# Norm work spread over ScalarE, VectorE and GpSimd, hT tracked per token block, and residual updates dealt out by chunk

## The chip, the cores and the metric

The kernel runs on the 8 cores of one Trainium2 chip. Each core has its own queues: TensorE (PE, matmuls), VectorE (DVE), ScalarE (ACT), GpSimd (POOL) and the SyncE queue (SP). The time is in device microseconds and is that of the slowest core. Every core works on 1024 tokens of its own plus 128 tokens before them (the halo), and no core waits for another.

## The reference

One decoder layer on x of 8192 x 2048. A vector c gives nine modulation vectors mod[0..8] of 2048 each. The layer is a feed-forward block, a mixer and a second feed-forward block, and all three begin with the same modulated RMS norm.

```python
def rms_norm(x, g):
    y = x * lax.rsqrt(jnp.mean(x * x, axis=-1, keepdims=True) + EPS)
    return y * g
def modulate(h, shift, scale):
    return h * (1 + scale) + shift
def swiglu(h, w_gu, w_down):
    g, u = jnp.split(h @ w_gu, 2, axis=-1)
    return (jax.nn.silu(g) * u) @ w_down
mod = silu(c) @ w_ada + b_ada
h = modulate(rms_norm(x, g_ffn1), mod[0], mod[1])
x = x + 0.5 * mod[2] * swiglu(h, w_ffn1_gu, w_ffn1_down)
h = modulate(rms_norm(x, g_mix), mod[3], mod[4])
u_pool, q, k, v, ga, gb = jnp.split(h @ w_in, split_idx, axis=-1)
y_pool = multiscale_pool(u_pool, pool_mix, pool_scale) @ w_pool_up
y_attn = swa_sink_attention(q, k, v, ...) @ w_attn_up
merged = sigmoid(ga) * y_pool + sigmoid(gb) * y_attn
x = x + mod[5] * (merged @ w_o)
h = modulate(rms_norm(x, g_ffn2), mod[6], mod[7])
x = x + 0.5 * mod[8] * swiglu(h, w_ffn2_gu, w_ffn2_down)
```

The feed-forward width is 5632. Weights come as float32 and are cast to bf16 by the DMA that loads them.

## The kernel before

Everything is kept transposed: a chunk is 128 of the 2048 channels on the partitions, and the tokens run along the free axis. xT holds the residual stream in float32 as 16 chunks of 1152 tokens, hT the normed input of the next block in bf16 in the same shape. TB1 cuts the 1152 tokens into three blocks of 384 (first feed-forward block and q, k, v), TB2 the 1024 own tokens into two blocks of 512 (mixer and second feed-forward block).

A small scheduler writes one program for each engine in the order of the Python code and puts a wait in front of an instruction where a Res (a record of the last writer and of the readers) asks for it. Engines run their programs strictly in order. There is one Res for each chunk of xT (xres) and one for each chunk of hT (hres), whatever tokens an instruction touches; a matmul group over one token block waits for all of hres. DVE, ACT and POOL also wait for their own earlier writes to a Res.

**Weights** go through a ring of slots, each a tile of 1 MB in bf16: six slots in the two feed-forward blocks, four in the mixer. POOL issues all these DMAs, when the slot that a tile needs has been read by PE, so that a weight issue in POOL's program waits for PE and all that stands behind it on POOL waits too.

**norm** (line 367) has two passes. The first squares each chunk on ACT into hT (line 369); PE then sums the squares over the channels with a matmul against ones, block after block into PSUM bank 7 (16 matmuls each), and each sum goes through a square root on ACT (line 363) and a reciprocal on DVE (line 365) into tmpC. The second pass goes chunk by chunk over all tokens: DVE multiplies xT, the channel's gain and tmpC into tmpA or tmpB in turn (line 380), and ACT adds the shift and writes hT (line 384). It runs three times: norm 0 ahead of the first feed-forward block, behind two modulation vectors computed on PE (compute_mod); norm 1 ahead of the mixer, with a barrier of PE, ACT and DVE behind it; norm 2 ahead of the second feed-forward block, with such a barrier ahead of it.

**ffn** (line 388) makes groups of 256 feed-forward channels, 22 of them. A unit of the first kind is two groups of 16 matmuls (gate and up), a Silu on ACT (line 414) and a product on DVE (line 416). A unit of the second kind is two matmuls (down) for a chunk m and a token block, and one DVE instruction that adds the gated result to xT (line 433). The units of group gi's gate and up are interleaved with the down units of group gi-2, so that the last two rounds hold down units alone: 48 each in the first block (16 chunks by three blocks), 32 each in the second.

**mixer**, at its end, has eight steps of stage_gu (gates and merging, 192 matmuls) and stage_down (32 units of two matmuls by w_o, chunk by chunk, two blocks each); stage_down(mp-1) follows stage_gu(mp), and stage_down(7) follows stage_down(6) directly. A counter uc over all units sends every third one to ACT (a copy out of PSUM times the gate, line 809) and POOL (the addition to xT, line 812), and the others to DVE in one instruction (line 816). Seven PSUM banks are used in turn, so PE is at most seven units ahead.

## Time and profile before

| what | value |
|---|---|
| median of 3 runs | 3249.94 us (3244.88 to 3590.92) |
| the profiled execution | 3248.18 us |
| its span, core 7, the slowest of 8 | 3246.5 us |
| spans of the eight cores | 3215.8 to 3246.5 us |
| PE busy | 2782.7 us (86%) |
| DVE busy | 1744.6 us (54%) |
| ACT busy | 432.1 us (13%) |
| POOL busy | 417.3 us (13%) |
| share of the chain that ended last | PE 77%, DVE 9%, DMA 7%, ACT 2%, POOL 2% |

The span runs from the first to the last instruction of the core; the execution's own time is 1.7 us more. The busy shares are averages over stages with different limits: norm 0 ends at about 209 us, the first feed-forward block at about 1349 us, norm 1 at about 1394 us, the mixer at about 2247 us, norm 2 at about 2305 us.

### The profile page before, as it was taken

How to read it: one execution, taken by the hardware profiler on the slowest of the kernel's cores; microseconds unless marked ns; L12 is line 12 of the kernel's file. 1: busy time of each engine (PE TensorE's matmuls, PEld its weight loads, DVE VectorE, ACT ScalarE, POOL GpSimd, SP SyncE). 2: the span in 40 equal slices, each digit the busy share in tenths (PEclk: the TensorE clock that was granted, in tenths of full speed). 3: DMA queues.
4: the chain of work that ended last, by engine and by line, in shares of the span. 5: the costliest groups of instructions: out<-in, count | busy, mean ns of one | idle time of the engine just before them, and what ended most of it. 6: DMA issues, size and time to landing. Idle time of an engine off the chain costs nothing.

```text
span 3246.5 us, 45433 instructions; the slowest of 8 cores (3215.8 to 3246.5 us)
## 1 busy us (share of the span) xinstructions
PE 2782.7 (86%) x16166; PEld 1407.0 (43%) x16166; DVE 1744.6 (54%) x2503; ACT 432.1 (13%) x638; POOL 417.3 (13%) x382
## 2 busy tenths in 40 slices
PE   0157999999999999577588899996699999999997
PEld 0134556666666665234244343342244444444442
DVE  0041556666666667777832334334356666666667
ACT  2030000000000000343211112114300000000000
POOL 1101010011011000003411223324000000000000
PEclk9978999999999999887589999998799999999999
DMA  9959674674675576248987436436145555555532
GB/s 202 142 60 139 82 105 71 99 105 71 86 105 84 73 105 98 33 52 105 145 103 93 69 52 91 66 52 91 27 65 78 79 78 79 78 78 79 78 66 104
DMA packets 427511, 281.45 MB, mean 87 GB/s; under 512 B 15136, under 2 KB 409504, under 8 KB 427040
## 3 DMA queue, kind: packets, MB, share of 16 engines
q0 software_dynamic: 421968, 257.97, 58.5%
q1 hardware_dynamic: 5328, 20.60, 1.8%
q8 instruction: 138, 2.26, 0.3%
q14 instruction: 77, 0.63, 0.1%
HBM read 528.10 MB, written 8.39 MB: 165 GB/s over the span
## 4 chain that ended last, share of the span: by engine, by line
PE 77%; DVE 9%; DMA 7%; issue 2%; ACT 2%; POOL 2%; another core or an unknown queue 0%; DVEq 0%; ACTq 0%; POOLq 0%
PE ps L326 77%; DMA arena<-w_ada 4%; DVE arena L433 2%; DMA arena<-w_ffn_down 2%; DVE arena L660 2%; DVE arena L365 1%; POOL arena L812 1%; DVE arena L380 1%; ACT arena L384 1%; DVE arena L816 1%; DVE arena L720 1%; ACT arena L369 1%; DMA arena<-w_ffn_gu 1%; DVE arena L658 0%
## 5 line engine op out<-in xcount | busy, mean ns | idle before, releaser
L326 PE MATMUL ps<-arena 128*128 128x384 bf16 (+4 forms) x16166 | 2782.7, 331 | 456.1 <-DMA arena<-w_ada 148.8
L326 PEld LDWEIGHTS ps<-arena 128*128 128x128 bf16 (+1 forms) x16166 | 1407.0, 99 | 1831.3 <-issue 682.6
L433 DVE SCALAR_TENSOR_TENSOR arena<-ps,arena 128x384 f32<-128x384 f32 (+1 forms) x1760 | 1125.2, 667 | 113.5 <-PE ps L326 11.5
L416 DVE TENSOR_TENSOR arena<-arena,ps 128x384 bf16<-128x384 f32 (+1 forms) x220 | 133.8, 608 | 720.9 <-PE ps L326 720.9
L414 ACT ACTIVATE arena<-ps 128x384 f32<-128x384 f32 (+1 forms) x220 | 117.3, 533 | 1817.7 <-PE ps L326 1060.3
L271 POOL DMA_DIRECT2D arena<-w_ffn_gu x88 | 100.9, 1149 | 938.5 <-PE ps L326 938.2
L816 DVE SCALAR_TENSOR_TENSOR arena<-ps,arena 128x512 f32<-128x512 f32 x171 | 121.0, 747 | 58.6 <-PE ps L326 34.0
L271 POOL DMA_DIRECT2D arena<-w_ffn_down x44 | 30.7, 697 | 898.6 <-PE ps L326 898.6
L365 DVE RECIPROCAL arena<-arena 128x512 f32<-128x512 f32 (+1 forms) x30 | 90.8, 3025 | 64.6 <-ACT arena L363 64.6
L271 POOL DMA_DIRECT2D arena<-w_ada x72 | 84.0, 1169 | 252.3 <-PE ps L326 251.4
L812 POOL TENSOR_TENSOR arena<-arena 128x512 f32<-128x512 f32 x85 | 106.3, 1268 | 67.5 <-DVE arena L816 64.9
L786 DVE TENSOR_TENSOR arena<-arena,ps 128x512 f32<-128x512 f32 x32 | 22.0, 688 | 142.6 <-PE ps L326 142.6
L271 POOL DMA_DIRECT2D arena<-w_in x29 | 33.3, 1151 | 456.4 <-PE ps L326 456.4
L342 DVE TENSOR_TENSOR arena<-ps,arena 128x16 f32<-128x16 f32 x9 | 1.5, 169 | 163.0 <-PE ps L326 163.0
L784 DVE TENSOR_TENSOR arena<-arena,ps 128x512 f32<-128x512 f32 x32 | 22.0, 688 | 124.6 <-PE ps L326 112.3
L809 ACT ACTIVATE arena<-ps,arena 128x512 f32<-128x512 f32 x85 | 58.4, 687 | 114.8 <-POOL arena L812 78.2
L380 DVE SCALAR_TENSOR_TENSOR arena<-arena 128x1152 f32<-128x1152 f32 (+1 forms) x48 | 64.0, 1371 | 5.0 <-ACT arena L384 4.6
L369 ACT ACTIVATE arena<-arena 128x1152 bf16<-128x1152 f32 (+1 forms) x48 | 50.8, 1117 | 98.8 <-DVE arena L433 52.6
L384 ACT ACTIVATE arena<-arena 128x1152 bf16<-128x1152 f32 (+1 forms) x48 | 58.5, 1220 | 23.6 <-DVE arena L380 21.1
L660 DVE RECIPROCAL arena<-arena 128x512 f32<-128x512 f32 x16 | 53.7, 3353 | 1.6
L643 POOL TENSOR_TENSOR arena<-arena 128x512 bf16<-128x512 f32 x32 | 40.7, 1272 | 58.3 <-ACT arena L635 47.9
L635 ACT ACTIVATE arena<-ps 128x512 f32<-128x512 f32 x64 | 35.4, 595 | 65.8 <-DVE arena L643 45.9
(45 smaller groups left out, 266.7 us busy)
## 6 DMA issues: line engine op xcount, KB each, us to landing
arena<-w_ffn_gu POOLq DMA_DIRECT2D x88, 1024.0 KB, 12.8
arena<-w_ada POOLq DMA_DIRECT2D x72, 1024.0 KB, 14.2
arena<-w_ffn_down POOLq DMA_DIRECT2D x44, 1024.0 KB, 11.3
arena<-w_in POOLq DMA_DIRECT2D x24, 1024.0 KB, 10.3
arena<-xT SPq DMA_DIRECT2D x16, 576.0 KB, 19.0
arena<-w_o POOLq DMA_DIRECT2D x8, 1024.0 KB, 7.9
yT<-arena SPq DMA_DIRECT2D x16, 512.0 KB, 2.6
arena<-w_pool_up POOLq DMA_DIRECT2D x8, 512.0 KB, 11.7
```

What stands on the lines that cost most here:

```text
L271: S.dma("pool", (lambda e, dst=dst, src=src: e.dma_start(out=dst, in_=src)), f"slot{sl}", reads=(), writes=[sres[sl]] if k == 0 else [])
L326: ins = e.matmul(out_ap, l, r, start=(i == 0), stop=(i == n - 1), **kw)
L365: S.op("dve", lambda e: e.reciprocal(out=out_ap, in_=out_ap), reads=writes, writes=writes)
L369: S.op("act", lambda e, c=c: e.activation(out=hT[:, c, t0:t1], in_=xT[:, c, t0:t1], func=AF.Square), reads=[xres[c]], writes=[hres[c]])
L380: S.op("dve", lambda e, c=c, tb_=tb_: e.scalar_tensor_tensor(out=tb_[:, t0:t1], in0=xT[:, c, t0:t1], scalar=a_v[k][:, c:c + 1], in1=tmpC[: ...
L384: S.op("act", lambda e, c=c, tb_=tb_: e.activation(out=hT[:, c, t0:t1], in_=tb_[:, t0:t1], func=AF.Identity, bias=mod[:, shift_i * 16 + c: ...
L414: S.op("act", lambda e: e.activation(out=sg[q][:, 0:n], in_=pg[:, 0:n], func=AF.Silu), reads=[rg], writes=[sgres[q]])
L416: S.op("dve", lambda e: e.tensor_tensor(out=act[sl_][jj][:, b0:b1], in0=sg[q][:, 0:n], in1=pu[:, 0:n], op=ALU.mult), reads=[ru, sgres[q]], ...
L433: S.op("dve", lambda e: e.scalar_tensor_tensor(out=xT[:, m, b0:b1], in0=po[:, 0:n], scalar=gate_v[gate_k][:, m:m + 1], in1=xT[:, m, b0:b1] ...
L660: S.op("dve", lambda e: e.reciprocal(out=rec_t, in_=den_t), reads=[den_r], writes=[rec_r])
L812: S.op("pool", lambda e, m=m, b0=b0, b1=b1, qq=qq: e.tensor_tensor(out=xT[:, m, b0:b1], in0=xT[:, m, b0:b1], in1=xo_t[qq], op=ALU.add), re ...
L816: S.op("dve", lambda e, po=po, m=m, b0=b0, b1=b1: e.scalar_tensor_tensor(out=xT[:, m, b0:b1], in0=po[:, :], scalar=gate_v[1][:, m:m + 1], ...
```

## The change

- **hT by block.** Each chunk of hT gets nine Res, one per 128 tokens (hres2); a reader or writer names those of its own tokens (hrc, hr). A matmul group over one token block waits for the chunks of that block alone.
- **norm, first pass.** The 16 squares are dealt out by chunk: six stay on ACT, six go to DVE and four to POOL, there as a product of xT with itself (tensor_tensor).
- **norm, second pass.** It runs token block by token block, and in each block chunk by chunk. Even chunks keep the old pair (DVE product of three, ACT shift). For odd chunks POOL multiplies xT by tmpC, and DVE applies gain and shift in one tensor_scalar. Four quarter buffers in tmpA and tmpB are used, two by the even and two by the odd chunks. tmpC is tracked by block.
- **ffn.** In the last two groups (the two rounds with down units alone) the chunks m = 2, 5, 8, 11 and 14 go by ACT and POOL instead of DVE, with two new buffers xo.
- **stage_down.** The same choice by chunk, m % 3 == 2, takes the place of every third unit by the counter.

```diff
@@ -224,10 +224,20 @@
         gs_v = [der[:, 96:112], der[:, 112:128], der[:, 128:144]]
 
         xres = [Res() for _ in range(NCH)]
-        hres = [Res() for _ in range(NCH)]
+        hres2 = [[Res() for _ in range(TT // 128)] for _ in range(NCH)]
+
+        def hrc(c, b0, b1):
+            return hres2[c][b0 // 128:(b1 + 127) // 128]
+
+        def hr(b0, b1):
+            return [r for c in range(NCH) for r in hrc(c, b0, b1)]
         bres = [Res() for _ in range(8)]
         sres = [Res() for _ in range(NSLOT)]
         R = {k: Res() for k in ("par", "cpar", "mod", "der", "sc", "ones", "tmpA", "tmpB", "tmpC")}
+
+        nrm_t = [tmpA[:, 0:512], tmpA[:, 512:1024], tmpB[:, 0:512], tmpB[:, 512:1024]]
+        nrm_tr = [Res() for _ in range(4)]
+        nrm_r = {b0: Res() for (b0, _b1) in TB1 + TB2}
 
         psrr = [0]
 
@@ -366,24 +376,42 @@
 
         def norm(k, shift_i, t0, t1, tbs, mid_hook=None):
             for c in range(NCH):
-                S.op("act", lambda e, c=c: e.activation(out=hT[:, c, t0:t1], in_=xT[:, c, t0:t1], func=AF.Square),
-                     reads=[xres[c]], writes=[hres[c]])
+                sel = c % 8
+                if sel in (0, 3, 6):
+                    S.op("act", lambda e, c=c: e.activation(out=hT[:, c, t0:t1], in_=xT[:, c, t0:t1], func=AF.Square),
+                         reads=[xres[c]], writes=hrc(c, t0, t1))
+                elif sel in (1, 4, 7):
+                    S.op("dve", lambda e, c=c: e.tensor_tensor(out=hT[:, c, t0:t1], in0=xT[:, c, t0:t1], in1=xT[:, c, t0:t1], op=ALU.mult),
+                         reads=[xres[c]], writes=hrc(c, t0, t1))
+                else:
+                    S.op("pool", lambda e, c=c: e.tensor_tensor(out=hT[:, c, t0:t1], in0=xT[:, c, t0:t1], in1=xT[:, c, t0:t1], op=ALU.mult),
+                         reads=[xres[c]], writes=hrc(c, t0, t1))
             for (b0, b1) in tbs:
                 mm_group(banks[7][:, 0:b1 - b0], [(ones[:, :], hT[:, c, b0:b1]) for c in range(NCH)],
-                         hres + [R["ones"]], bres[7])
-                rsqrt_dve(tmpC[:, b0:b1], banks[7][:, 0:b1 - b0], D * EPS, [bres[7]], [R["tmpC"]])
+                         hr(b0, b1) + [R["ones"]], bres[7])
+                rsqrt_dve(tmpC[:, b0:b1], banks[7][:, 0:b1 - b0], D * EPS, [bres[7]], [nrm_r[b0]])
             if mid_hook is not None:
                 mid_hook()
-            tm = [(tmpA, R["tmpA"]), (tmpB, R["tmpB"])]
-            for c in range(NCH):
-                tb_, tr_ = tm[c % 2]
-                S.op("dve", lambda e, c=c, tb_=tb_: e.scalar_tensor_tensor(out=tb_[:, t0:t1], in0=xT[:, c, t0:t1],
-                                                                            scalar=a_v[k][:, c:c + 1], in1=tmpC[:, t0:t1],
-                                                                            op0=ALU.mult, op1=ALU.mult),
-                     reads=[xres[c], R["tmpC"], R["der"]], writes=[tr_])
-                S.op("act", lambda e, c=c, tb_=tb_: e.activation(out=hT[:, c, t0:t1], in_=tb_[:, t0:t1], func=AF.Identity,
-                                                                 bias=mod[:, shift_i * 16 + c: shift_i * 16 + c + 1], scale=1.0),
-                     reads=[tr_, R["mod"]], writes=[hres[c]])
+            for (b0, b1) in tbs:
+                n = b1 - b0
+                for c in range(NCH):
+                    q = c % 4
+                    tq = nrm_t[q][:, 0:n]
+                    if c % 2 == 0:
+                        S.op("dve", lambda e, c=c, tq=tq, b0=b0, b1=b1: e.scalar_tensor_tensor(
+                            out=tq, in0=xT[:, c, b0:b1], scalar=a_v[k][:, c:c + 1], in1=tmpC[:, b0:b1], op0=ALU.mult, op1=ALU.mult),
+                            reads=[xres[c], nrm_r[b0], R["der"]], writes=[nrm_tr[q]])
+                        S.op("act", lambda e, c=c, tq=tq, b0=b0, b1=b1: e.activation(
+                            out=hT[:, c, b0:b1], in_=tq, func=AF.Identity, bias=mod[:, shift_i * 16 + c: shift_i * 16 + c + 1], scale=1.0),
+                            reads=[nrm_tr[q], R["mod"]], writes=hrc(c, b0, b1))
+                    else:
+                        S.op("pool", lambda e, c=c, tq=tq, b0=b0, b1=b1: e.tensor_tensor(
+                            out=tq, in0=xT[:, c, b0:b1], in1=tmpC[:, b0:b1], op=ALU.mult),
+                            reads=[xres[c], nrm_r[b0]], writes=[nrm_tr[q]])
+                        S.op("dve", lambda e, c=c, tq=tq, b0=b0, b1=b1: e.tensor_scalar(
+                            out=hT[:, c, b0:b1], in0=tq, scalar1=a_v[k][:, c:c + 1], scalar2=mod[:, shift_i * 16 + c: shift_i * 16 + c + 1],
+                            op0=ALU.mult, op1=ALU.add),
+                            reads=[nrm_tr[q], R["der"], R["mod"]], writes=hrc(c, b0, b1))
 
         def ffn(name, wgu, wd, gate_k, tbs, hook, final_out=False):
             sbf, sf32 = scratch_alloc(scratch_end)
@@ -392,6 +420,8 @@
             sg = [sf32(512) for _ in range(2)]
             sgres = [Res() for _ in range(2)]
             sgi = [0]
+            xo = [sf32(512) for _ in range(2)]
+            xor_ = [Res() for _ in range(2)]
 
             def make_gu(gi):
                 slg, srg = W.pop((name, "g", gi), [(v3(16, 256), kview(wgu)[:, :, gi * 256:(gi + 1) * 256])])
...
@@ -405,10 +435,10 @@
-                             [srg] + hres, rg)
+                             [srg] + hr(b0, b1), rg)
...
@@ -430,9 +460,17 @@
                     po, ro = ps_next()
                     mm_group(po[:, 0:n], [(td[:, jj, m * 128:(m + 1) * 128], act[sl_][jj][:, b0:b1]) for jj in range(2)],
                              [srd, ares[sl_][0], ares[sl_][1]], ro)
-                    S.op("dve", lambda e: e.scalar_tensor_tensor(out=xT[:, m, b0:b1], in0=po[:, 0:n], scalar=gate_v[gate_k][:, m:m + 1],
-                                                                 in1=xT[:, m, b0:b1], op0=ALU.mult, op1=ALU.add),
-                         reads=[ro, xres[m], R["der"]], writes=[xres[m]])
+                    if gi >= NG - 2 and m % 3 == 2:
+                        qq = (m // 3 + ti) % 2
+                        S.op("act", lambda e: e.activation(out=xo[qq][:, 0:n], in_=po[:, 0:n], func=AF.Copy,
+                                                           scale=gate_v[gate_k][:, m:m + 1]),
+                             reads=[ro, R["der"]], writes=[xor_[qq]])
+                        S.op("pool", lambda e: e.tensor_tensor(out=xT[:, m, b0:b1], in0=xT[:, m, b0:b1], in1=xo[qq][:, 0:n], op=ALU.add),
+                             reads=[xor_[qq], xres[m]], writes=[xres[m]])
+                    else:
+                        S.op("dve", lambda e: e.scalar_tensor_tensor(out=xT[:, m, b0:b1], in0=po[:, 0:n], scalar=gate_v[gate_k][:, m:m + 1],
+                                                                     in1=xT[:, m, b0:b1], op0=ALU.mult, op1=ALU.add),
+                             reads=[ro, xres[m], R["der"]], writes=[xres[m]])
                     if last and final_out and ti == len(tbs) - 1:
                         S.dma("sp", lambda e: e.dma_start(out=yT_d[m * 128:(m + 1) * 128, :], in_=xT[:, m, HALO:TT]),
                               "st", reads=[xres[m]], writes=[])
...
@@ -804,8 +842,8 @@
                         mm_group(po[:, :], [(two[:, jj, m * 128:(m + 1) * 128], merged[sl_][jj][:, o0:o1]) for jj in range(2)],
                                  [r_, mgres[sl_][0], mgres[sl_][1]], ro)
                         uc[0] += 1
-                        if uc[0] % 3 == 0:
-                            qq = (uc[0] // 3) % 2
+                        if m % 3 == 2:
+                            qq = uc[0] % 2
                             S.op("act", lambda e, po=po, m=m, qq=qq: e.activation(out=xo_t[qq], in_=po[:, :], func=AF.Copy,
                                                                                    scale=gate_v[1][:, m:m + 1]),
                                  reads=[ro, R["der"]], writes=[xo_r[qq]])
```

All other matmul groups that read hT (q, k, v, the pool input, the two gates) change from hres to hr of their tokens in the same way as the two shown.

## Rows read from the trace of the kernel before

**Rows 1.** Timeline around both feed-forward ends: start, length, engine, instruction, [idle before].

```profile
1280.23 68.20 DVE L433 SCALAR_TENSOR_TENSOR arena<-ps,arena 128x384 f32<-128x384 f32 x104
...
1349.94 4.85 PE L326 MATMUL ps<-arena 128*128 128x384 bf16 x16 [4.75 <-ACT arena L369]
...
3188.89 54.56 DVE L433 SCALAR_TENSOR_TENSOR arena<-ps,arena 128x512 f32<-128x512 f32 x72
```

**Rows 2.** Timeline of the mixer: stage_gu(2), and stage_down(1) behind it.

```profile
1853.43 0.60 ACT L782 ACTIVATE arena<-ps 128x512 f32<-128x512 f32 x1 [3.23 <-PE ps L326]
...
1884.56 0.60 ACT L782 ACTIVATE arena<-ps 128x512 f32<-128x512 f32 x1 [4.58 <-PE ps L326]
...
1891.37 0.69 DVE L786 TENSOR_TENSOR arena<-arena,ps 128x512 f32<-128x512 f32 x1 [4.42 <-PE ps L326]
...
1892.16 0.69 DVE L788 TENSOR_TENSOR arena<-arena 128x512 bf16<-128x512 f32 x1
...
1900.66 2.49 POOL L812 TENSOR_TENSOR arena<-arena 128x512 f32<-128x512 f32 x2 [1.66 <-DVE arena L816]
...
1903.26 2.92 DVE L816 SCALAR_TENSOR_TENSOR arena<-ps,arena 128x512 f32<-128x512 f32 x4 [1.23 <-PE ps L326]
```

**Rows 3.** Line 782 (gate sigmoids): durations ns min/median/max, first and last start.

```profile
L782 ACT ACTIVATE arena<-ps x32: 597/597/598, 1743.2 to 2193.4; 128x512 f32<-128x512 f32 x32
```

**Rows 4.** Stretch of stage_down(1): busy of PE, PEld, DVE, ACT, POOL; PEclk, DMA, GB/s.

```profile
1904.00:1908.00 4.00, 3.07 (x12) 0.97 (x12) 2.67 (x5) 1.29 (x2) 2.49 (x2) 1.00 0.09 12
```

**Rows 5.** Timeline of norm 0 and the first group of the feed-forward block.

```profile
165.40 1.14 POOL L271 DMA_DIRECT2D arena<-w_ada  x1 [8.40 <-PE ps L326]
...
165.95 4.64 PE L326 MATMUL ps<-arena 128*128 128x384 bf16 x16 [1.24 <-DVE arena L350]
...
184.32 2.75 DVE L380 SCALAR_TENSOR_TENSOR arena<-arena 128x1152 f32<-128x1152 f32 x2
...
209.39 36.88 PE L326 MATMUL ps<-arena 128*128 128x384 bf16 x320 [28.57 <-ACT arena L384]
...
227.73 0.56 DVE L416 TENSOR_TENSOR arena<-arena,ps 128x384 bf16<-128x384 f32 x1 [4.64 <-PE ps L326]
...
243.79 1.15 POOL L271 DMA_DIRECT2D arena<-w_ffn_gu  x1 [1.60 <-PE ps L326]
```

**Rows 6.** Timeline of norm 2 and the second feed-forward block's first units.

```profile
2247.64 15.24 ACT L369 ACTIVATE arena<-arena 128x1024 bf16<-128x1024 f32 x16 [4.37 <-DVE arena L816]
2248.10 2.28 POOL L271 DMA_DIRECT2D arena<-w_ffn_gu  x2 [0.34 <-issue]
...
2281.49 2.48 DVE L380 SCALAR_TENSOR_TENSOR arena<-arena 128x1024 f32<-128x1024 f32 x2
...
2321.57 0.69 DVE L416 TENSOR_TENSOR arena<-arena,ps 128x512 bf16<-128x512 f32 x1 [6.29 <-PE ps L326]
```

**Rows 7.** Timeline: DVE and POOL at the same moment, in the attention and the pooling mixer.

```profile
1505.18 1.28 POOL L643 TENSOR_TENSOR arena<-arena 128x512 bf16<-128x512 f32 x1
1505.36 1.66 DVE L643 TENSOR_TENSOR arena<-arena 128x512 bf16<-128x512 f32 x1 [0.79 <-ACT arena L635]
...
1723.04 1.14 POOL L271 DMA_DIRECT2D arena<-w_in  x1 [7.16 <-PE ps L326]
1723.54 0.67 DVE L711 TENSOR_SCALAR arena<-arena 128x128 f32<-128x128 f32 x1 [0.48 <-ACT arena L708]
```

**Rows 8.** By line: count, busy, mean ns, idle; last three: ns min/median/max.

```profile
L433 DVE SCALAR_TENSOR_TENSOR arena<-ps,arena 128x384 f32<-128x384 f32 x1056 | 622.3, 614 | 76.2 <-PE ps L326 11.0 <-DVE arena L433 0.5
L720 DVE TENSOR_TENSOR arena<-arena 128x1136 f32<-128x1136 f32 x20 | 26.9, 1343 | 2.1
...
L812 POOL TENSOR_TENSOR arena<-arena x85: 1254/1268/1288, 1832.8 to 2245.4; 128x512 f32<-128x512 f32 x85
...
L816 DVE SCALAR_TENSOR_TENSOR arena<-ps,arena x171: 741/750/754, 1831.9 to 2246.7; 128x512 f32<-128x512 f32 x171
...
L711 DVE TENSOR_SCALAR arena<-arena x8: 286/286/669, 1633.9 to 1723.5; 128x128 f32<-128x128 f32 x8
```

More of the change, by code:

```diff
@@ L774, in stage_gu @@
                         pga, r1 = ps_next()
-                        mm_group(pga[:, :], [(tga[:, kc, mm * 128:(mm + 1) * 128], hT[:, kc, b0:b1]) for kc in range(16)], [rga] + hres, r1)
+                        mm_group(pga[:, :], [(tga[:, kc, mm * 128:(mm + 1) * 128], hT[:, kc, b0:b1]) for kc in range(16)], [rga] + hr(b0, b1), r1)
                         pyp, r2 = ps_next()
@@ L778, in stage_gu @@
                         pgb, r3 = ps_next()
-                        mm_group(pgb[:, :], [(tgb[:, kc, mm * 128:(mm + 1) * 128], hT[:, kc, b0:b1]) for kc in range(16)], [rgb] + hres, r3)
+                        mm_group(pgb[:, :], [(tgb[:, kc, mm * 128:(mm + 1) * 128], hT[:, kc, b0:b1]) for kc in range(16)], [rgb] + hr(b0, b1), r3)
                         pya, r4 = ps_next()
```

10 lines of the change are left out of this document (5 added, 5 removed).

## The prediction

> **What bounds the kernel now.** I read the chain that ended last first (PE 77%), then the timeline wherever PE stands still. Three kinds of stretch are left to the change.
> (1) The two ends of the feed-forward blocks, where only down units remain. DVE is busy without a gap: 104 updates in 68.20 us, 0.656 us each, and 72 in 54.56 us, 0.758 us each [rows 1]. PE waits for banks there.
> (2) stage_down in the mixer. The reader should look at what POOL and DVE wait for: POOL's pair of additions waited 1.66 us for DVE, and DVE's four updates came after a gap of 1.23 us [rows 2]. The cause is in the code: with every third unit on POOL, the two token blocks of one chunk often fall to different engines, and both write the same xres, so they take turns. From the sigmoid at 1853.43 to the one at 1884.56 are three gate units of 10.38 us [rows 2]; from 1853.43 to the last at 2193.4 are 23 of them and five stage_downs [rows 2, 3], so a stage_down costs PE (340.0 - 238.7) / 5 = 20.3 us.
> (3) The three norms, where PE only sums squares: norm 0 from 165.95 to 209.39 [rows 5], norm 1 from 1349.94 [rows 1], norm 2 from 2247.64 [rows 6]. The second pass ahead of PE's start takes 25.1 us in norm 0 (184.32 to 209.39) [rows 5]; norm 1 has the same instructions.
>
> **Gain: the two ends.** 10 of 32 chunk turns leave DVE: 30 units of 0.656 us in the first block, 20 of 0.758 us in the second [rows 1]. That is 19.7 + 15.2 = **35 us**, if POOL keeps up. Nine units then hold six DVE updates (3.9 us) and three additions of 384 columns on POOL, between 0.95 us (in proportion to L812's 1.268 us for 512 columns) and 1.27 us each [rows 8], 2.9 to 3.8 us: DVE still sets the pace. DVE isn't slowed by the neighbour: L816's 171 updates, one input in PSUM, ran beside POOL within 741 to 754 ns [rows 8]. ACT's copies were not on DVE's path before and aren't now.
>
> **Gain: stage_down.** With the choice by chunk, both blocks of a chunk stay on one engine and no turn is taken. Six units hold four DVE updates (3.0 us at 0.75) and two additions (2.5 us) [rows 8], so DVE sets the pace. DVE gets free at 1892.85, 1.5 us after PE's last gate matmul (the product L786 begins at 1891.37) [rows 2]; the 32nd unit needs the bank of the 25th, behind 17 DVE updates, 12.75 us, and runs 0.44 us itself: 14.7 us instead of 20.3. The first six stage_downs give 5.5 us each, 33 us. The last two run back to back: 54.1 us from 2193.4 to 2247.5 [rows 3, 6], and after the change 8.3 us up to DVE's start (1884.56 to 1892.85 in rows 2) plus 44 updates of 0.75 us, 41.3: 12.8 us less. Together **45 us**. Of the queues: POOL issues the next weights ahead of these additions as before. Their transfers are over by 1904 (DMA share 0.09 from there) [rows 4], some 2 us before the next gate stage would now begin (1891.4 + 14.7), so I cost this cover at nothing; without it each microsecond of lateness is lost eight times.
>
> **What the norms lose.** DVE and POOL exclude one another when both take inputs from SBUF. A DVE product of two SBUF tensors that lasts 0.69 us took 1.66 us beside POOL's, and ended 0.56 us after POOL's end at 1506.46 [rows 7]. The tensor_scalar of 128 columns (median 0.286) took 0.669 us beside a weight issue on POOL and ended with it [rows 7, 8], so I take it as excluded too.
> The Trainium skill, page SBUF — State Buffer, section Who interferes with whom, says the same: a DVE instruction with two SBUF inputs, or in a two-port mode, contends with a GpSimd instruction that reads SBUF, and the second to start blocks for the whole of the first. The trace agrees (1.66 us); by that rule, which speaks against this split, the forecast is the serial sum, and without it the first rival below.
> Every square on DVE and POOL has two SBUF inputs, and so has every new product of the second pass. They run as one queue.
>
> Unknown prices. POOL at 384 columns: 0.95 to 1.27 us, I take 1.0 (a fixed part like DVE's: 1343 ns less 1136 columns at 1.04 ns is 0.16 us [rows 8]); at 512: 1.27. At 1152 columns: between 1.93 (each further column at DVE's 1.04 ns) and 2.85 (in proportion); I take 2.7, with that fixed part, and likewise 2.4 at 1024. The ends move a norm's four squares by -3.1 and +0.6 us.
> The Trainium skill's GPSIMD Engine Reference, section 3.1, gives 4497 ns for 2048 columns; with the row at 512 that makes an estimate of 1.0 us at 384 and 2.6 at 1152. The sum would be the same.
> The tensor_scalar at 384 columns: 0.29 (L711 as it is) to 0.55 us (one column a cycle on top); I take 0.42, and 0.48 at 512. DVE's product of three: 0.61 and 0.75 (L433, L816) [rows 8].
>
> **Squares.** Norm 1: before, ACT squared each chunk behind its last update, and the sums began 1.5 us after the last one (1348.4) [rows 1]. Now DVE's six squares stand behind all its updates: 6 x 1.36 (L720) + 4 x 2.7 = 19.0 us in one queue, POOL's first 1.5 us early, about 1 us hidden in eight changes of hand: 16.5 us after the last update. Loss 15 us. Norm 0: ACT's squares lay under the weight loads of the modulation. Now POOL's stand behind the weight issue of 165.40, which waits for PE's last modulation tile [rows 5], and DVE's behind the modulation's own DVE work. The sums begin at about 183.5 instead of 165.95: 17.5 us. Norm 2: ACT's 15.24 us were bare [rows 6]; now 6 x 1.23 + 4 x 2.4 = 17.0 us, less 0.9, DVE's first two beside POOL's weight issues of 2.28 us: 1 us lost.
>
 I take 1.9 and 2.4, nearer to the row that shows a change of hand. POOL does two products ahead, during the reciprocals.
> Norm 1: 24 x 1.9 - 2 = 43.6 us instead of 25: loss 18.6, all of it on the path, since the barrier behind norm 1 makes tracking by block worthless there.
> Norm 0: the pass begins at 184.32 + 17.5 = 201.8 [rows 5] and ends at 245.4. PE has done the first two blocks by then and needs the third unit (6.5 us, between full and half clock) and three more at 5.35 (243.79 less 227.73 makes 16.1 for three) [rows 5]: group 0 ends at 268 instead of 243.8. Loss 24 us. The next weights are issued at that end [rows 5], so nothing is made up.
> Norm 2: 16 x 2.4 - 2.5 = 35.9 us; the second unit then runs 8.5 us and ends 44.4 us after the pass began, before 40.1 (2281.49 to 2321.57) [rows 6]. With the squares 5 us lost.
> Losses: 15 + 18.6 + 24 + 5 = **63 us**.
>
> **Sum.** 80 gained, 63 lost: 17 us less than the execution's 3248.2, so 3231; against the median of the runs, which is 1.8 us above that execution, **3233 us**. The unknown prices alone make 3205 to 3255.
>
> **Rivals.**
> A. No exclusion for these shapes. For it: L816 and L812 ran side by side undisturbed [rows 8]; against it: that DVE form has one SBUF input, and the two rows of DVE with POOL [rows 7]. Then POOL's squares decide (165.4 + 1.1 + 10.8, so 11.4 late in norm 0, 8 in norm 1, 3 early in norm 2), the pass costs 24.7 us as before, and work by block lets PE begin earlier: norm 0 about 0, norm 1 loses 8, norm 2 gains 15. Time 3250 - 80 - 7 = 3163 us. Chance 0.15.
> B. The new dealing in stage_down gains nothing, because POOL's additions, now in pairs behind the weight issues, or the transfers themselves become what comes last. For it: the transfers end only 2 us ahead; against it: POOL's 2.5 us in every 3.0. Then 3233 + 45 = 3278 us. Chance 0.07.
> C. Slower than before: every change between DVE and POOL in the second pass waits for a semaphore and hides nothing, 2.4 us a pair (2.9 at 512). DVE's in-order program alternates a product that needs no POOL with a tensor_scalar that does, so DVE can take the port first and then stand. Norm 0 then loses 36 us, norm 1 46, norm 2 13: 95 in all, 3265 us. Each 0.1 us a pair costs 6.4 us, so it decides from 2.17 us a pair on. Against it: POOL may run two products ahead. Chance 0.16.
> The forecast has 0.62.
>
> **How the numbers follow.** The range reaches from the forecast over C and part of the way to A: 3178 to 3270. Two per cent, about what a measurement of this kernel can tell from no change, is 65 us. Faster by more than that needs A nearly in full: 0.16. Slower by more needs B and C together: 0.04. Within: 0.80.
>
> **What would show it.** In the changed profile: no DVE gap of 1.2 us in stage_down and sigmoids that return after about 15 us more than the gate units; 66 and 44 DVE updates in the two ends; POOL and DVE squares without overlap, DVE's 1.36 us stretched to about 4 us where POOL is in the way; a second pass of about 44 us in norm 1. Squares and products running side by side at their own lengths would prove me wrong towards A, pairs of 2.4 us towards C. If PE waits for w_pool_up or w_attn_up at the start of each gate stage, the cover of 2 us was not there.

## The result, and the profile after

The changed kernel took 3220.38 us (median of 8 runs, 3215.29 to 3228.38) against 3248.39 us for the kernel before, measured again beside it: a ratio of 0.992, 95% interval 0.9908 to 0.9932. That is 26 us less (22 to 30), where 17 less were forecast. All ratios and differences of times here leave out executions in which one half of the chip ran at a lower clock; the medians and lowest-to-highest figures of some kernels still hold such executions. The profiled execution has a span of 3217.6 us on its slowest core, core 6 (before: 3246.5 on core 7).

The two ends, in the timeline of the changed kernel (start, length, engine, line, operation, [idle before]); they answer to [rows 1]:

```profile
1296.28 2.58 DVE L471 SCALAR_TENSOR_TENSOR arena<-ps,arena 128x384 f32<-128x384 f32 x4
1299.31 31.36 DVE L471 SCALAR_TENSOR_TENSOR arena<-ps,arena 128x384 f32<-128x384 f32 x48 [0.46 <-PE ps L336]
1331.13 14.39 DVE L471 SCALAR_TENSOR_TENSOR arena<-ps,arena 128x384 f32<-128x384 f32 x22 [0.46 <-DVE arena L471]
...
1343.73 6.42 ACT L381 ACTIVATE arena<-arena 128x1152 bf16<-128x1152 f32 x6
1345.40 11.72 POOL L387 TENSOR_TENSOR arena<-arena 128x1152 bf16<-128x1152 f32 x4
...
1345.77 1.77 DVE L369 COPY arena<-arena 128x16 f32<-128x16 f32 x1 [0.17 <-DVE arena L352]
1347.46 13.42 DVE L384 TENSOR_TENSOR arena<-arena 128x1152 bf16<-128x1152 f32 x6
...
1361.03 4.81 PE L336 MATMUL ps<-arena 128*128 128x384 bf16 x16 [16.79 <-DVE arena L384]
...
3169.47 39.43 DVE L471 SCALAR_TENSOR_TENSOR arena<-ps,arena 128x512 f32<-128x512 f32 x52
...
3208.60 2.67 POOL L468 TENSOR_TENSOR arena<-arena 128x512 f32<-128x512 f32 x2 [0.92 <-ACT arena L465]
```

74 updates stand where 104 stood and 52 where 72 stood: 1296.28 to 1345.52 is 49.2 us instead of 68.2, and 39.43 instead of 54.56. So 19.0 and 15.1 us left DVE's two last stretches, as forecast (19.7 and 15.2).

The second end did not become 15.1 us shorter, though. In the last round POOL's pairs of additions return every 3.61 us (2.69 for the pair, 0.92 waiting for ACT's copy), while DVE's four updates beside them need 3.03. The buffer rule, qq = (m // 3 + ti) % 2, explains the wait: with two blocks it gives the first copy of a chunk the buffer that POOL's latest addition still reads, so the copy waits for POOL and POOL for the copy. Where the buffers alternate, POOL keeps up: with three blocks in the first end, in stage_down, and once in this end, between its two rounds (four additions in 5.34 us). This is read from the code and the trace; no run tried another rule. POOL's last addition ends 2.4 us after DVE's last update (3211.27 against 3208.90), and the span ends 7.8 to 8.7 us after that update on the eight cores, 3.0 before; what the last stores add to this was not separated. From the last product of the gate and up units (line 446, before line 416) to the end of the span it is 48.0 us instead of 58.2 (medians of the cores): 10 us were gained.

Then read what follows the first stretch: the sums of squares start at 1361.03, 15.5 us after the last update. Before, they started 1.5 us after it. In between, DVE's squares (6 in 13.42 us) and POOL's (4 in 11.72 us) run at the same time by the clock, and even a copy of 16 columns takes 1.77 us beside POOL's first square (0.17 in n7 below, which has no squares on POOL). Alone, DVE's take 1.28 us each and POOL's 2.1 (n7 and n2 below): one queue of both is 16.1 us, and from 1345.40 to 1360.9 are 15.5.

stage_down, by the gate sigmoids (line 820) around the second of them and at the end of the stage; DVE's updates of the last two stage_downs; and line 854 in the list by line (busy us, mean ns, idle before). They answer to [rows 2, 3]:

```profile
1902.10 0.60 ACT L820 ACTIVATE arena<-ps 128x512 f32<-128x512 f32 x1 [4.58 <-PE ps L336]
1928.14 0.60 ACT L820 ACTIVATE arena<-ps 128x512 f32<-128x512 f32 x1 [3.42 <-PE ps L336]
...
2187.98 0.60 ACT L820 ACTIVATE arena<-ps 128x512 f32<-128x512 f32 x1 [4.58 <-PE ps L336]
...
2196.19 17.39 DVE L854 SCALAR_TENSOR_TENSOR arena<-ps,arena 128x512 f32<-128x512 f32 x23
2214.04 15.88 DVE L854 SCALAR_TENSOR_TENSOR arena<-ps,arena 128x512 f32<-128x512 f32 x21 [0.46 <-DVE arena L854]
...
L854 DVE SCALAR_TENSOR_TENSOR arena<-ps,arena 128x512 f32<-128x512 f32 x176 | 124.6, 747 | 9.5 <-DVE arena L854 0.5
```

From one sigmoid to the next across a stage_down are 26.04 us; the gate unit in it is 10.38 [rows 2], which leaves 15.7 (before 20.3, forecast 14.7). DVE stood idle only 9.5 us in 176 updates. The two lines of the kernel before, and the changed kernel's POOL beside them:

```profile
L816 DVE SCALAR_TENSOR_TENSOR arena<-ps,arena 128x512 f32<-128x512 f32 x171 | 121.0, 747 | 58.6 <-PE ps L326 34.0
L812 POOL TENSOR_TENSOR arena<-arena 128x512 f32<-128x512 f32 x85 | 106.3, 1268 | 67.5 <-DVE arena L816 64.9
...
L850 POOL TENSOR_TENSOR arena<-arena 128x512 f32<-128x512 f32 x80 | 101.8, 1272 | 25.6 <-ACT arena L847 19.7
```

POOL had waited 64.9 us for DVE's updates; now it waits mostly for ACT's copies. The turns are gone. The last two stage_downs end at 2229.9, 42.0 us after the last sigmoid, instead of 54.1. Six times 4.6 (less 0.9 for the first one, where a stage_down had cost 19.3) and 12.1 make 39 us.

The second pass of norm 0, DVE and POOL side by side; it answers to [rows 5]:

```profile
191.98 0.52 DVE L401 SCALAR_TENSOR_TENSOR arena<-arena 128x384 f32<-128x384 f32 x1
192.42 0.47 DVE L411 TENSOR_SCALAR arena<-arena 128x384 bf16<-128x384 f32 x1
...
194.41 0.61 DVE L401 SCALAR_TENSOR_TENSOR arena<-arena 128x384 f32<-128x384 f32 x1
194.63 1.24 POOL L408 TENSOR_TENSOR arena<-arena 128x384 f32<-128x384 f32 x1 [0.36 <-DVE arena L411]
194.94 1.15 DVE L411 TENSOR_SCALAR arena<-arena 128x384 bf16<-128x384 f32 x1
...
196.00 0.61 DVE L401 SCALAR_TENSOR_TENSOR arena<-arena 128x384 f32<-128x384 f32 x1
196.23 1.24 POOL L408 TENSOR_TENSOR arena<-arena 128x384 f32<-128x384 f32 x1 [0.36 <-DVE arena L411]
```

The first two lines are DVE alone: 0.52 and 0.47 us. With POOL at work the tensor_scalar lasts 1.15 us and ends 0.2 us after POOL's product (196.09 against 195.87), and the pattern returns every 1.60 us (2.07 at 512 columns). This tensor_scalar does not wait for POOL's data: POOL is by then at the odd chunk of the next pair. POOL's next product starts 0.14 us after the tensor_scalar's end (196.23 against 196.09), since it needs the buffer that this end frees. From the pass's first instruction to PE's start on the last block it is 37.6 us in norm 0 (191.98 to 229.59) instead of 25.1; DVE's part of the pass of norm 2 took 31.2 us (2260.87 to 2292.1).

PE in norm 0 and group 0:

```profile
174.96 5.28 PE L336 MATMUL ps<-arena 128*128 128x384 bf16 x16 [16.15 <-DVE arena L384]
...
204.23 7.26 PE L336 MATMUL ps<-arena 128*128 128x384 bf16 x32 [15.50 <-DVE arena L411]
217.01 7.69 PE L336 MATMUL ps<-arena 128*128 128x384 bf16 x32 [5.53 <-DVE arena L411]
229.59 27.03 PE L336 MATMUL ps<-arena 128*128 128x384 bf16 x256 [4.89 <-ACT arena L404]
```

The sums start 15.7 us after the start of the modulation's last instruction on DVE (159.27); before it was 0.8 (165.95 against 165.17). Two units of group 0 are done while the pass still runs: that is the tracking by block.

### The profile page after: what moved, and what is told of

The parts are those of the page before. It is cut to its first block, busy times and chain, and to the rows that moved or that the text cites. A ratio compares the mean times of both kernels' runs of the same rounds, so it can differ in the third digit from the quotient of the medians.

```text
span 3217.6 us, 46002 instructions; the slowest of 8 cores (3194.8 to 3217.6 us)
## 1 busy us (share of the span) xinstructions
PE 2757.0 (86%) x16166; PEld 1410.3 (44%) x16166; DVE 1803.9 (56%) x2556; ACT 404.4 (13%) x669; POOL 583.5 (18%) x503
## 4 chain that ended last, share of the span: by engine, by line
PE 76%; DVE 10%; DMA 8%; issue 3%; ACT 1%; POOL 1%; another core or an unknown queue 0%; DVEq 0%; POOLq 0%; ACTq 0%; SPq 0%
PE ps L336 76%; DMA arena<-w_ada 4%; DMA arena<-w_ffn_down 2%; DVE arena L411 2%; DVE arena L698 1%; DVE arena L384 1%; DVE arena L375 1%; DVE arena L854 1%; DVE arena L471 1%; DMA arena<-w_ffn_gu 1%; DVE arena L758 0%; DMA arena<-w_attn_up 0%; DMA arena<-bias_tab 0%; DVE arena L696 0%
## 5 line engine op out<-in xcount | busy, mean ns | idle before, releaser
L471 DVE SCALAR_TENSOR_TENSOR arena<-ps,arena 128x384 f32<-128x384 f32 (+1 forms) x1710 | 1093.5, 667 | 107.8 <-PE ps L336 7.7
L281 POOL DMA_DIRECT2D arena<-w_ffn_gu x88 | 101.2, 1152 | 889.7 <-PE ps L336 889.7
L850 POOL TENSOR_TENSOR arena<-arena 128x512 f32<-128x512 f32 x80 | 101.8, 1272 | 25.6 <-ACT arena L847 19.7
L408 POOL TENSOR_TENSOR arena<-arena 128x384 f32<-128x384 f32 (+1 forms) x64 | 83.8, 1312 | 79.6 <-DVE arena L375 42.0
L281 POOL DMA_DIRECT2D arena<-w_in x29 | 33.5, 1156 | 356.3 <-PE ps L336 356.3
L411 DVE TENSOR_SCALAR arena<-arena 128x384 bf16<-128x384 f32 (+1 forms) x64 | 74.3, 1161 | 0.0
L468 POOL TENSOR_TENSOR arena<-arena 128x384 f32<-128x384 f32 (+1 forms) x50 | 55.4, 1109 | 69.4 <-ACT arena L465 59.5
L847 ACT ACTIVATE arena<-ps,arena 128x512 f32<-128x512 f32 x80 | 50.9, 686 | 84.0 <-PE ps L336 84.0
L404 ACT ACTIVATE arena<-arena 128x384 bf16<-128x384 f32 (+1 forms) x64 | 41.1, 642 | 73.6 <-DVE arena L401 73.6
```

The costliest lines, as they stand in the source:

```text
L281: S.dma("pool", (lambda e, dst=dst, src=src: e.dma_start(out=dst, in_=src)), f"slot{sl}", reads=(), writes=[sres[sl]] if k == 0 else [])
L408: S.op("pool", lambda e, c=c, tq=tq, b0=b0, b1=b1: e.tensor_tensor(out=tq, in0=xT[:, c, b0:b1], in1=tmpC[:, b0:b1], op=ALU.mult), reads=[x ...
L411: S.op("dve", lambda e, c=c, tq=tq, b0=b0, b1=b1: e.tensor_scalar(out=hT[:, c, b0:b1], in0=tq, scalar1=a_v[k][:, c:c + 1], scalar2=mod[:, ...
L468: S.op("pool", lambda e: e.tensor_tensor(out=xT[:, m, b0:b1], in0=xT[:, m, b0:b1], in1=xo[qq][:, 0:n], op=ALU.add), reads=[xor_[qq], xres[ ...
L471: S.op("dve", lambda e: e.scalar_tensor_tensor(out=xT[:, m, b0:b1], in0=po[:, 0:n], scalar=gate_v[gate_k][:, m:m + 1], in1=xT[:, m, b0:b1] ...
L850: S.op("pool", lambda e, m=m, b0=b0, b1=b1, qq=qq: e.tensor_tensor(out=xT[:, m, b0:b1], in0=xT[:, m, b0:b1], in1=xo_t[qq], op=ALU.add), re ...
```

## The experiments

Each ratio is to the kernel before on the same chip; one per cent is 32.5 us. The chips differ a little, so kernels are compared with one another by their ratios, and the microseconds beside them are worked out from these.

| kernel | ratio (95%) | against before |
|---|---|---|
| the change | 0.992 (0.9908 to 0.9932) | -26 us |
| n1, the change with the old norm | 0.9817 (0.9781 to 0.9853) | -59 |
| n2, the new norm alone | 1.0102 (1.0073 to 1.0131) | +33 |
| n3, stage_down alone | 0.987 (0.9835 to 0.9905) | -42 |
| n4, the ends alone | 0.9939 (0.992 to 0.9957) | -20 |
| n5, the change without blocks | 0.9976 (0.9965 to 0.9987) | -8 |
| n6, root in PSUM | 0.9882 (0.9864 to 0.99) | -38 |
| n7, no squares on POOL | 0.9861 (0.9843 to 0.9878) | -45 |
| n8, two inputs in POOL's square | one run, 3235.22 us | |
| n9, another norm, early squares | 0.9715 (0.9695 to 0.9735) | -93 |
| n10, as n9, squares late | 0.9761 (0.9744 to 0.9779) | -78 |
| n11, the ends, early squares | 0.9926 (0.9907 to 0.9944) | -24 |

**n1 and n2: the norm out, and the norm alone.** n1 has the norm of before in the changed kernel; n2 has the new norm with the tail of before:

```diff
-                    if gi >= NG - 2 and m % 3 == 2:
...
+                    S.op("dve", lambda e: e.scalar_tensor_tensor(out=xT[:, m, b0:b1], in0=po[:, 0:n], ...
-                        if m % 3 == 2:
+                        if uc[0] % 3 == 0:
```

Expected of n1:

> The changed kernel with the norm of the kernel before (all squares on ScalarE, second pass chunk by chunk on VectorE and ScalarE). My theory: the two ends (34 us) and stage_down (39 us) give 73 us, and the norm split takes 42 us back, so without the split about 3248 - 73 = 3175 us (3168 to 3184). Rival: the split is worth its keep because PE begins each feed-forward block earlier; then this kernel is no faster than the changed one, 3220 us or more.

Expected of n2:

> The new norm and tracking by block alone, with the feed-forward ends and stage_down as before. My theory: 16 us lost in norm 0, 14 and 12 in norm 1, 1 to 2 gained in norm 2, so about 3248 + 41 = 3289 us (3278 to 3300). Rival, the split neutral: 3248 us or less.

By their ratios n1 is 59 us under the kernel before (48 to 71), where 73 were expected, and n2 33 over it (24 to 43), where 41 were expected. So the new norm costs 33 us both ways, taken out of the change or put in alone. The 14 us that n1 fell short are found in n4.

**n3 and n4: the two gains, each alone.** The edits are those of the change to stage_down and to make_down, put into the kernel before.

Expected of n3:

> Only the dealing out by chunk in stage_down. My theory: 4.6 us in each of six stage_downs and 12 us in the last two, 39 us: about 3209 us (3204 to 3214). Rival: part of that is only seen beside the other parts, and weights or the squares of norm 2 take it back: 3220 to 3248 us.

Expected of n4:

> Only the two ends of the feed-forward blocks with chunks 2, 5, 8, 11, 14 on ScalarE and GpSimd. My theory: 50 VectorE updates less, 19 + 15 us: about 3214 us (3209 to 3220). Rival: GpSimd's bursts of three additions hold the end of norm 1's squares back and only the second end counts: 3233 us.

n3 gave 42 us (31 to 54): the rows' 39 and no more. n4 gave 20 (14 to 26) and not the 34 that left DVE in the rows. Its second end gains 10 us, as in the change (47.9 us instead of 58.2 from the last product to the end of the span), and its first end 6 of 19 (75.3 us before, 68.9 in n4, from the last product of the gate and up units to the table load ahead of the first root of norm 1; medians of the cores). The timeline of n4 shows where the rest of the 19 went:

```profile
1288.88 48.54 DVE L443 SCALAR_TENSOR_TENSOR arena<-ps,arena 128x384 f32<-128x384 f32 x74
...
1335.14 0.58 ACT L437 ACTIVATE arena<-ps,arena 128x384 f32<-128x384 f32 x1 [0.76 <-POOL arena L440]
1335.62 16.94 ACT L369 ACTIVATE arena<-arena 128x1152 bf16<-128x1152 f32 x16
...
1352.81 4.26 PE L326 MATMUL ps<-arena 128*128 128x384 bf16 x16 [16.67 <-ACT arena L369]
```

ACT used to square each chunk behind its last update while DVE went on. Now ACT has copies in the last round, its squares stand in program order behind the last copy, and all 16 of them are bare: the sums start 15.4 us after the last update, with the old norm. By its time n4 is near the rival too, and the end of the squares is indeed held back; but what holds it back in the trace is ACT's order, not POOL's bursts: ACT's last copy waited 0.8 us for POOL, and its squares then took 16.9 us. In n2, with the old end and the new norm, it is 8.2 us, since POOL's squares run under the updates there; the last of them, DVE's six and the sums (core 3 of n2):

```profile
1367.58 2.11 POOL L387 TENSOR_TENSOR arena<-arena 128x1152 bf16<-128x1152 f32 x1 [3.73 <-DVE arena L463]
1371.64 0.16 DVE L352 TENSOR_TENSOR arena<-ps,arena 128x16 f32<-128x16 f32 x1
...
1371.99 7.69 DVE L384 TENSOR_TENSOR arena<-arena 128x1152 bf16<-128x1152 f32 x6
...
1379.83 4.39 PE L336 MATMUL ps<-arena 128*128 128x384 bf16 x16 [11.71 <-DVE arena L384]
```

The four cases together: 1.5 us (before), 8.2 (norm alone), 15.4 (ends alone), 15.5 (both).

**n11: is it that?** n4 with ACT's squares of norm 1 issued within the last round:

```diff
+                    if last and not final_out and ti == len(tbs) - 1:
+                        for c in ([m - 2] if m >= 2 else []) + ([m - 1, m] if m == NCH - 1 else []):
+                            S.op("act", ... AF.Square) ...
```

> The kernel before with the new ends alone, as in the earlier run that gave 20 us, but ScalarE's squares of norm 1 are issued inside the last round of f1, each two chunks behind its update, where they had stood behind the last copy. Theory (the ends give 19 and 15 us, and 14 of it went to the squares, which VectorE's long last round had hidden and which ScalarE, in order behind the copies, could no longer start early): 34 us under the kernel before on the same chip, ratio 0.9895, and the sums of norm 1 start 2 to 4 us after the last update instead of 15.4. Rival (the 14 us have another cause, such as the weights of the mixer arriving no earlier): 20 us under the kernel before, ratio 0.994, whatever the start of the sums.

The sums start 6.2 us after the last update (1340.03 against 1333.83) instead of 15.4, but the last round is 2.4 us longer than in n4:

```profile
1324.12 0.58 ACT L437 ACTIVATE arena<-ps,arena 128x384 f32<-128x384 f32 x1 [0.76 <-POOL arena L440]
1324.60 3.26 ACT L448 ACTIVATE arena<-arena 128x1152 bf16<-128x1152 f32 x3
1327.76 1.04 ACT L437 ACTIVATE arena<-ps,arena 128x384 f32<-128x384 f32 x2
```

ACT is now full: three copies and three squares are 4.9 us and their waits for POOL's buffers 0.5, while DVE needs 3.9 us for the six updates beside them. The stretch of 75.3 us before and 68.9 in n4 is 62.4 us in n11 (medians of the cores): reordering brought back 6.4 us of the 14. The time says 24 us (18 to 30) against n4's 20 (14 to 26). That the squares are bare because they stand behind ACT's copies is shown in the trace; that all 14 us would come back is not, and by the time alone n11 and n4 can't be told apart.

**n5: the tracking.** The change, with hT tracked by whole chunk again:

```diff
-            return hres2[c][b0 // 128:(b1 + 127) // 128]
+            return hres2[c]
-            return [r for c in range(NCH) for r in hrc(c, b0, b1)]
+            return [hres2[c][0] for c in range(NCH)]
```

> The changed kernel with the tracking of hT by token block undone: a reader of any block again waits for all blocks of every chunk; the split of the norm, the ends and stage_down stay. Theory (tracking lets the first matmul unit start when the first block's pass is done, which hides about 10 us of the longer pass of norm 0 and about 8 us of norm 2): 18 us over the changed kernel, 3238 us. Rival (the units behind a norm wait for something else, weights or DMA issue, so that the tracking is worth nothing): 3220 us, within 5 us of the changed kernel.

18 us over the change, by the ratios. PE's rows of n5 show the two units of group 0 gone from under the pass:

```profile
199.97 2.76 PE L336 MATMUL ps<-arena 128*128 128x384 bf16 x16 [0.82 <-ACT arena L373]
243.59 18.57 PE L336 MATMUL ps<-arena 128*128 128x384 bf16 x96 [40.86 <-ACT arena L404]
```

**n6: who holds what.** The change, with the reciprocal root copied to PSUM, so that DVE's product of three reads one tensor from SBUF instead of two:

```diff
+                S.op("act", lambda e, ...: e.activation(out=banks[pk][:, 0:b1 - b0], in_=tmpC[:, b0:b1], func=AF.Copy), ...
-                            out=tq, in0=xT[:, c, b0:b1], scalar=a_v[k][:, c:c + 1], in1=tmpC[:, b0:b1], ...
+                            out=tq, in0=xT[:, c, b0:b1], scalar=a_v[k][:, c:c + 1], in1=banks[pk][:, 0:n], ...
```

> The changed kernel with one of the two SBUF inputs of VectorE's scalar_tensor_tensor in the norm's second pass moved to PSUM (ScalarE copies the reciprocal root there, one copy a block). Theory (VectorE and GpSimd exclude each other when VectorE has two SBUF inputs, and VectorE's tensor_scalar is the one that waits for GpSimd): the pair of 1.60 us at 384 columns falls to between 1.2 and 1.45 us, because GpSimd can start its product during VectorE's first instruction; 9 to 18 us over the three norms, 3202 to 3211 us. Rival 1 (the tensor_scalar alone holds the port, or the pair is a chain of semaphores): the pair stays at 1.60 us and the time at 3220 us, a few us more for the copies. Rival 2 (reading PSUM makes VectorE's instruction slower by as much): the instruction of 0.61 us goes to 0.7 or more and nothing is gained.

12 us less than the change. The pair in n6:

```profile
200.58 0.60 DVE L405 SCALAR_TENSOR_TENSOR arena<-arena,ps 128x384 f32<-128x384 f32 x1
200.80 0.99 POOL L412 TENSOR_TENSOR arena<-arena 128x384 f32<-128x384 f32 x1 [0.36 <-DVE arena L415]
201.10 0.91 DVE L415 TENSOR_SCALAR arena<-arena 128x384 bf16<-128x384 f32 x1
...
201.93 0.60 DVE L405 SCALAR_TENSOR_TENSOR arena<-arena,ps 128x384 f32<-128x384 f32 x1
```

1.35 us a pair instead of 1.60. POOL's product takes the 0.99 us that it takes alone, beside DVE's product, and no longer 1.24. The tensor_scalar (0.47 alone) still ends behind POOL and lasts 0.91. So the exclusion is worth 0.25 us of the pair: n6 leaves the order and the semaphores between DVE and POOL as they were. The end of the tensor_scalar moved with the end of POOL's product, 0.2 us behind it in both kernels, which fits the same exclusion; no run took POOL away from the tensor_scalar alone. The wait for the buffer (0.36 us from POOL's end to its next start) is part of the pair in both. The Trainium skill, page SBUF — State Buffer, section Who interferes with whom, states that a DVE instruction with at most one SBUF input, outside the two-port modes, does not contend with GpSimd, and that tensor_scalar can enter such a mode; these rows agree on both (0.99 us undisturbed, 0.47 to 0.91 us).

**n7 and n8: POOL's squares.** n7 gives POOL's four to ACT; n8 keeps them on POOL and multiplies two different chunks.

```diff
-                if sel in (0, 3, 6):
+                if sel in (0, 2, 3, 5, 6):
```

```diff
-                    S.op("pool", ... in0=xT[:, c, t0:t1], in1=xT[:, c, t0:t1], op=ALU.mult),
+                    S.op("pool", ... in0=xT[:, c, t0:t1], in1=xT[:, c - 1, t0:t1], op=ALU.mult),
```

Expected of n7:

> The changed kernel with GpSimd's four squares of each norm given to ScalarE (10 on ScalarE, 6 on VectorE, none on GpSimd). Theory (VectorE's six squares wait for GpSimd's four, about 3.2 us for a couple of them at 1152 columns): the squares of norm 0 then end 10 to 11 us after their start instead of 15.7, those of norm 1 10 to 11 us after the last update instead of 15.5, those of norm 2 11 us after the start instead of 15.4; 10 to 19 us less in all, 3201 to 3210 us. Rival (ScalarE's ten squares of about 1.05 us are no sooner done than the 15 us that the three engines took, since other work of ScalarE stands ahead of them): under 5 us, 3215 to 3225 us.

Expected of n8:

> The changed kernel with GpSimd's square x*x replaced by a product of two different chunks, x[c]*x[c-1]; the sums of squares are then not those of the norm, so the output is another one. A measurement of one instruction: the square over 1152 columns took 2.1 us alone where the bound taken from GpSimd's additions was 2.7 us. Theory (one input read twice is cheaper than two): the product takes 2.6 to 2.8 us. Rival (the cost of GpSimd goes by elements and output type alone): it stays at 2.1 us. The time of the kernel moves by under 10 us either way.

n7 is 19 us under the change. Without POOL's squares beside them, DVE's six squares take half the time:

```profile
163.54 7.70 DVE L384 TENSOR_TENSOR arena<-arena 128x1152 bf16<-128x1152 f32 x6
...
171.39 5.06 PE L336 MATMUL ps<-arena 128*128 128x384 bf16 x16 [8.41 <-DVE arena L384]
...
1347.02 10.63 ACT L381 ACTIVATE arena<-arena 128x1152 bf16<-128x1152 f32 x10
```

7.70 us instead of 15.43 in norm 0; the sums start 8.0 us after the modulation (163.44) instead of 15.7, 9.1 after the last update in norm 1 (1348.8 to 1357.9), where it was 15.5, and 10.0 in norm 2 (2225.0 to 2235.0), where it was 15.4. These three differences (7.7, 6.4 and 5.4 us) add up to the 19 of the time. Two of POOL's prices, by line 387 (durations in ns, min/median/max), first the change, then n8:

```profile
L387 POOL TENSOR_TENSOR arena<-arena x12: 1902/2668/3302, 160.7 to 2238.8; 128x1152 bf16<-128x1152 f32 x8, 128x1024 bf16<-128x1024 f32 x4
```

```profile
L387 POOL TENSOR_TENSOR arena<-arena x12: 2351/3169/3797, 162.8 to 2252.3; 128x1152 bf16<-128x1152 f32 x8, 128x1024 bf16<-128x1024 f32 x4
```

The shortest (1024 columns) is 1.90 us for a square and 2.35 for a product of two tensors. In n2, where POOL squares while DVE reads PSUM, 1152 columns take 2.10 to 2.11 us (2.11 in the line above). The cheap square is one reason that the loss came out smaller than forecast, and the smaller one: by the rows the squares cost 29 us in all instead of 33.5. The product would have cost about the price that I had taken (2.35 against 2.4 us at 1024 columns).

**n9 and n10: what the runs point to.** Ends, stage_down and tracking as in the change; a norm without POOL: all squares on ACT, the pass by block on DVE (product of three) and ACT (shift), the next block's sums inside the pass. n9 issues the squares of norms 1 and 2 inside the work before them, n10 behind it:

```diff
+                    if mp == 7:
+                        if m >= 2:
+                            square("act", m - 2, HALO, TT)
```

Expected of n9:

> The changed kernel's ends, stage_down and tracking, with a norm of its own: all squares on ScalarE (norm 0 under the loads of w_ada; those of norm 1 inside the last round of f1, those of norm 2 inside the last stage_down, each two chunks behind its update, the last chunk on VectorE); no GpSimd in the norm; the second pass by token block on VectorE and ScalarE, the next block's sums and reciprocal put inside the pass of the block before. Theory (what the split costs is bare squares and VectorE waiting for GpSimd; what it gives is the tracking alone): against the changed kernel 28 us less at norm 0 (15 squares, 13 pass), 32 less at norm 1 (14 and 18), 24 less at norm 2 (13 and 11), 84 in all: 110 us under the kernel before on the same chip, ratio 0.966. Rival (ScalarE, in order, delays the copies of the ends when squares stand between them, and the ends grow again by 10 to 20 us each): 75 to 90 us under the kernel before, ratio 0.972 to 0.977.

Expected of n10:

> The same kernel as the one with all squares early, but the squares of norms 1 and 2 stand where the norm stands, all 16 on ScalarE, behind the last update. Theory (16 squares of about 1.05 us bare twice, of which the early version hides nearly all): 28 to 32 us slower than the early one, 80 us under the kernel before on the same chip, ratio 0.975. Rival (the squares start as the chunks come free, since ScalarE has little else to do at the ends): within 8 us of the early one.

n9 gave 3158.33 us, 93 under before and 67 under the change, where 110 and 84 were expected; n10 is 15 us slower, half of what was expected and twice the rival's figure. ACT is full in the last round again, as in n11. Up to the first root of norms 1 and 2 (from the last product of the gate and up units, and from the last gate sigmoid) n9 is 7 and 8 us shorter than n10 (medians of the cores), where 14 and 13 were expected. Norm 0 did nearly what was expected, by PE's rows of n9:

```profile
164.88 5.00 PE L336 MATMUL ps<-arena 128*128 128x384 bf16 x16 [1.24 <-DVE arena L360]
...
188.17 7.89 PE L336 MATMUL ps<-arena 128*128 128x384 bf16 x32 [8.11 <-ACT arena L412]
200.32 6.95 PE L336 MATMUL ps<-arena 128*128 128x384 bf16 x32 [4.26 <-ACT arena L412]
208.79 24.14 PE L336 MATMUL ps<-arena 128*128 128x384 bf16 x256 [1.51 <-ACT arena L412]
```

The sums start 0.8 us behind the modulation (164.10) and the third unit 43.9 us later, against 15.7 and 54.6 in the change: 26 us of the 28. The pass of norm 1 gained 12 of 18 us: over all cores, the median time from ACT's table load for the first root to the one for the mixer is 42.8 us, against 54.5 in the change and 42.2 before. With roots and reciprocals inside the pass, DVE stood 1.3 to 1.4 us for each root there.

## Why the prediction was right

The sign and the mechanism held: two gains that outweigh a norm that loses because DVE and POOL exclude one another, 3220 us against 3233 forecast. That the sum came so near is in part luck. The gains are 59 us by n1, where 80 were forecast, and the norm's loss is 33 by n1 and n2, where 63 were; the two errors cancel for the most part. By its steps:

- **The ends, 35 us.** DVE lost 19.0 and 15.1 us, but n4 gained 20. The step had two holes. It said that DVE still sets the pace, and worked that out at 384 columns alone; at 512 POOL's pairs, which wait for a buffer and return every 3.61 us, fell behind DVE's 3.03, and the second end gave 10 us instead of 15. And it said that ACT's copies are not on DVE's path, and did not name what is queued behind them on ACT, the squares of norm 1. The 14 us for these squares are in the prediction's sum, but under the norm's split; n1 and n4 show that the old norm pays them too. They are counted once, so the sum is not wrong by them, but the account is: the ends are worth 20 us, not 35, and of the 15 us for the squares of norm 1 the split alone would cost 6.7 (n2).
- **stage_down, 45 us.** 42 in n3, 39 by rows. The turns were the cause; each one lasts 15.7 us instead of 14.7. The cover of 2 us over the weight transfers held: from 1880 to 2200 DVE's updates are the only thing that the changed kernel's PE is listed as waiting for.

```profile
PE ps L336 <- DVE arena L854: 5.5, 21, 0.3
```

  (PE's waits in that stretch: us in total, times, longest.)
- **Squares.** One queue of both engines, as said. In norm 0 15 us lost (17.5 forecast), in norm 1 14 (15), in norm 2 nothing (1): the sums start 15.4 us after the last update, 15.5 before. The mis-sized term is POOL's square: 2.10 us, not 2.7. n7 prices the sharing: 19 us.
- **Second pass.** The pair was taken at 1.9 us and measured 1.60, below the lower bound of 1.77; at 512 columns 2.07, not 2.4. The three alone are 0.98 (two of POOL's in 1.95 us, during the reciprocals), 0.52 and 0.47 us, 1.97 in all, so 0.37 us of a pair lie over one another, where I had at most 0.26, twice the 0.13 from [rows 7]. So norm 1 lost 12.3 us in the pass, not 18.6 (the median over all cores, 42.2 to 54.5). This is the term of the losses that was furthest off. n6 shows that the reason given, the exclusion, was right for the product of three; for the tensor_scalar its end behind POOL's, in both kernels, fits it.
- **Norm 0 and 2 together.** From the modulation's end to the end of group 0 it is 94.8 us (159.3 to 254.1) against 78.6: 16 lost, 24 forecast. Norm 2 gained 1.9 us, 5 lost were forecast (72.2 us from the last update to the second unit's product, 74.1 before). The tracking's share is n5's 18 us, which the forecast had worked in without a figure of its own.
- **Losses in all.** 16 + 14 + 12.3 - 1.9 = 40 us by the rows, where 63 were forecast. With the gains by the rows, 19.0 + 10 + 39, that makes 28 us less; 26 were measured (22 to 30).
- **The rivals.** A (no exclusion) is ruled out by the 1.15 us of the tensor_scalar beside POOL, by the squares in one queue and by n6; B by n3; C by the pair of 1.60.

## What to carry to other kernels

Before work is moved to an idle in-order engine, list what stands behind it in that engine's program: here copies that took 19 us off VectorE pushed 14 us of squares into the open. And check in both places that the engine that gets the work keeps up, with its buffers: in the second end GpSimd's additions became what ended last, and 5 of 15 us were not gained. Splitting the squares between VectorE and GpSimd, both with two inputs in SBUF, divided nothing here (15.5 us against 16.1 for one after the other); moving one of VectorE's inputs to PSUM, or GpSimd's share to ScalarE, gave 12 and 19 us. A rule that alternates engines by a running count should be checked against the tiles that it writes: choosing by chunk instead of by unit was worth 42 us alone.

## What the runs showed of the hardware

- The loser of the exclusion may wait for more than one instruction. In norm 2 of the change POOL's four squares ran in a row, and one VectorE square, which had begun 1.0 us before the first of them, took 9.58 us and ended 1.1 us after the last (1.15 alone, six in 6.90 us in n7):

```profile
2232.22 9.58 DVE L384 TENSOR_TENSOR arena<-arena 128x1024 bf16<-128x1024 f32 x1
...
2233.25 7.47 POOL L387 TENSOR_TENSOR arena<-arena 128x1024 bf16<-128x1024 f32 x4
```

  In norms 0 and 1 the two engines took turns one by one, some 3 us for two squares. In n8's norm 2 POOL's four ran in a row too (9.26 us). There the one that had started first lost, unlike the rule in the prediction that the second to start is blocked. Why the engines alternate in one place and not in the other was not tried.
- GpSimd's square of one tensor is cheaper than its product of two: 1.90 against 2.35 us at 1024 columns. The Trainium skill's GPSIMD Engine Reference, section 3.1, calls its figure for tensor_tensor the floor of a two-input read; from its 4497 ns for 2048 columns and the 1.27 us of a 512-column addition here [rows 8], the estimate at 1152 is 2.6 us. The trace agrees for the product (2.35 at 1024, or 2.6 at 1152 in proportion) and differs for the square (2.10 at 1152).
